# Held units ahead of the last gates, and the residual added on TensorE instead of loaded, in a hybrid attention and RG-LRU layer on eight cores

## The diff under test

The residual is no longer loaded. VectorE multiplies `x_own` by alpha in place in step (15, 2), and behind the gates of block 15 TensorE turns it back: 16 calls of `residual`, each with a 128 x 64 piece of `x_own` stationary and the 128 x 128 identity streaming, put alpha * x into the two banks of `own_bank`, alternately on partitions 0 to 63 and 64 to 127. The units of "out" then add to it. VectorE takes `bn_stats` straight from `own_bank`, and the first pass of the LayerNorm reads `own_bank` instead of z; the sum into z goes. Three held units move from ("T", 1) to (15, 1), ahead of ("rec", 15, 1): (15, 1) now holds three, (15, 3) five, ("T", 0) one, ("T", 1) four. The order of `STREAM` stays as it was; the slots of some units change: "out" 0 units 6 and 7 and "out" 1 unit 0 now take the ring slots of the three moved units, and the second eight slots of `raw_more`, which before went to these and the next five, go to the eight units behind them. The parameters and the host's preparation of `residual` go as well, and an unused tile keeps the place of `resid`.

```diff
--- before.py
+++ after.py
@@ -45,15 +45,15 @@
 EARLY = 7
 BEFORE += [(("rn", p), k) for p in range(2) for k in range(EARLY)]
 HELD = [(("rn", p), k) for p in range(2) for k in range(EARLY, KT - 2)]
-TAIL = {0: HELD[5:6], 1: HELD[6:-1], 2: [(("rn", 0), KT - 2), (("rn", 0), KT - 1)], 3: [HELD[-1], (("rn", 1), KT - 2)],
+TAIL = {0: HELD[8:9], 1: HELD[9:-1], 2: [(("rn", 0), KT - 2), (("rn", 0), KT - 1)], 3: [HELD[-1], (("rn", 1), KT - 2)],
         4: [(("rn", 1), KT - 1)] + [(("out", 0), k) for k in range(4)],
         5: [(("out", 0), k) for k in range(4, HK)] + [(("out", 1), k) for k in range(HK)],
         6: [(("out", 0), k) for k in range(HK, KT)], 7: [(("out", 1), k) for k in range(HK, KT)]}
 
 BATCHES = [(t, j) for t in range(1, KT - 1) for j in (1, 3)]
 BATCH = {b: BEFORE[len(BEFORE) * i // len(BATCHES):len(BEFORE) * (i + 1) // len(BATCHES)] for i, b in enumerate(BATCHES)}
-BATCH[KT - 1, 1] = []
-BATCH[KT - 1, 3] = HELD[:5]
+BATCH[KT - 1, 1] = HELD[:3]
+BATCH[KT - 1, 3] = HELD[3:8]
 STEPS = [("A", u) for u in range(XU)] + [(t, j) for t in range(1, KT) for j in range(4)] + [("T", i) for i in range(len(TAIL))]
 
 ATT = 3
@@ -168,7 +168,7 @@
         mixed = sb("mixed", [P, 2, CHUNK])
         mixed_t = sb("mixed_t", [P, KT, OWN])
         z = sb("z", [P, 2, CHUNK])
-        resid = sb("resid", [P, 2, CHUNK])
+        sb("rest_of_split_place", [P, 2, CHUNK])
 
         first_place = ExitStack()
         kv_hi = sb("kv_hi", [P, 2, UNIT], F32R, where=first_place)
@@ -373,8 +374,6 @@
                 for half in range(2):
                     pool.dma_start(ln_gb[OWN * half:OWN * half + OWN, n, :, :].rearrange("p a n -> p (a n)"),
                                    ln[n, half].partition_broadcast(OWN)).then_inc(last_landed, 16)
-            pool.wait_ge(items_done, DONE["rec", KT - 1, 1])
-            pool.dma_start(resid[:, :, :], residual).then_inc(last_landed, 16)
 
         @block.scalar
         def _(act):
@@ -715,13 +714,9 @@
                 dve.wait_ge(*read_of(("at", p)))
                 V.tensor_tensor(mixed[:, p, :], mixed[:, p, :], sig_ma[:, p, :], ALU.add).then_inc(mixed_ready, 1)
 
-            def residual_sum(p):
+            def sum_stats(p):
                 dve.wait_ge(items_done, DONE["own", ("out", p), KT - 1])
-                dve.wait_ge(last_landed, 80)
-                V.scalar_tensor_tensor(z[:, p, :], resid[:, p, :], ALPHA, own_bank[:, bank_turn(("out", p))[0], :], ALU.mult, ALU.add
-                                       ).then_inc(z_ready, 1)
-                dve.wait_ge(z_ready, p + 1)
-                V.bn_stats(stats[:, p, :], z[:, p, :]).then_inc(stats_ready, 1)
+                V.bn_stats(stats[:, p, :], own_bank[:, bank_turn(("out", p))[0], :]).then_inc(stats_ready, 1)
 
             V.memset(warm, 0.0).then_inc(zeros_ready, 1)
             V.memset(table_sb[BUCKETS:BUCKETS + 1, :], NEG_INF).then_inc(table_filled, 1)
@@ -769,6 +764,9 @@
                 elif j == 2 and c != "T":
                     if c + 1 < KT:
                         wx_low(c + 1, 0)
+                    else:
+                        dve.wait_ge(items_done, DONE["own", ("mr", 1), KT - 1])
+                        V.tensor_scalar(x_own[:, :, :], x_own[:, :, :], ALPHA, None, ALU.mult).then_inc(x_scaled, 1)
                     norm_square(c - 1)
                     if c == 1:
                         dve.wait_ge(k_turned, 1)
@@ -794,7 +792,7 @@
                 elif j in (3, 5):
                     merge(0 if j == 3 else 1)
                 elif j == 7:
-                    residual_sum(0)
+                    sum_stats(0)
 
                 for g in GROUPS:
                     if READ_AT.get(g) == step and g[0] == "q":
@@ -816,7 +814,7 @@
                     dve.wait_ge(gr_saved, 2)
                     dve.wait_ge(own_kept, EARLY)
                     V.tensor_tensor(h_own[:, 0:EARLY, :], h_own[:, 0:EARLY, :], g_rnn_t[:, 0:EARLY, :], ALU.mult).then_inc(branch_ready, 1)
-            residual_sum(1)
+            sum_stats(1)
 
             dve.wait_ge(stats_ready, 2)
             V.bn_aggr(moments[:, :], stats[:, :, :].rearrange("p a n -> p (a n)")).then_inc(mom_ready, 1)
@@ -826,8 +824,9 @@
             V.tensor_tensor(spread[:, 2:3], spread[:, 2:3], spread[:, 2:3], ALU.mult).then_inc(diff_sq, 1)
             dve.wait_ge(diff_sq, 1)
             V.scalar_tensor_tensor(spread[:, 3:4], spread[:, 1:2], LN_EPS, spread[:, 2:3], ALU.add, ALU.add).then_inc(var_ready, 1)
+            dve.wait_ge(last_landed, 64)
             for p in range(2):
-                V.scalar_tensor_tensor(z[:, p, :], z[:, p, :], spread[:, 0:1], ln_gb[:, 0, p, :], ALU.subtract, ALU.mult
+                V.scalar_tensor_tensor(z[:, p, :], own_bank[:, bank_turn(("out", p))[0], :], spread[:, 0:1], ln_gb[:, 0, p, :], ALU.subtract, ALU.mult
                                        ).then_inc(centred, 1)
             dve.wait_ge(std_ready, 1)
             V.reciprocal(spread[:, 6:7], spread[:, 5:6]).then_inc(rstd_ready, 1)
@@ -869,13 +868,22 @@
                              start=(u == 0), stop=(u == XU - 1))
                 return ins
 
+            def residual(p):
+
+
+                for k in (HK * p, HK * p + 4, HK * p + 1, HK * p + 5, HK * p + 2, HK * p + 6, HK * p + 3, HK * p + 7):
+                    n, b = k % HK // 4, k % 4
+                    mm(own_bank[OWN * n:OWN * n + OWN, bank_turn(("out", p))[0], b * P:b * P + P], x_own[:, k, :], ident[:, 0, :],
+                       start=(b == 0), stop=False)
+
             def own_unit(g, k, tokens):
+                kind = g[0]
                 pe.wait_ge(landed_sem(("own", g, k)), landed_count(("own", g, k)))
                 weights, bank = raw_of(("own", g, k)), bank_of(g)
                 last = GROUP_KS.get(g, KT) - 1
                 for n in range(2):
                     rows = slice(OWN * n, OWN * n + OWN)
-                    ins = mm(bank[rows], tokens[:, k, :], weights[:, CHUNK * n:CHUNK * n + CHUNK], start=(k == 0), stop=(k == last))
+                    ins = mm(bank[rows], tokens[:, k, :], weights[:, CHUNK * n:CHUNK * n + CHUNK], start=(k == 0 and kind != "out"), stop=(k == last))
                 ins.then_inc(items_done, 1)
 
             def recurrent_gates(t):
@@ -1028,6 +1036,10 @@
                     weigh_values(j // 2)
                 if step == ("T", 0):
                     recurrent_gates(KT - 1)
+                    pe.wait_ge(x_scaled, 1)
+                    for p in range(2):
+                        pe.wait_ge(*read_of(("mr", p)))
+                        residual(p)
 
             pe.wait_ge(mom_ready, 1)
             mm(misc[:, 0, 0:2], ident[:, 1, :], moments[:, :], start=True, stop=True)
...
```

More of the change, by code:

```diff
@@ L146, in hybrid_layer @@
 def hybrid_layer(nc, x_units, kv_units, wx_units, own_units, gate_units, chan, constants, one_hot,
-                 table, sinks, key_valid, keep, residual, ln, out):
+                 table, sinks, key_valid, keep, ln, out):
     with ExitStack() as ctx:
@@ L276, in hybrid_layer @@
         last_landed = sem("last_landed")
-        z_ready, stats_ready, mom_ready = sem("z_ready"), sem("stats_ready"), sem("mom_ready")
+        x_scaled = sem("x_scaled")
+        stats_ready, mom_ready = sem("stats_ready"), sem("mom_ready")
         mom_shared, mom_saved = sem("mom_shared"), sem("mom_saved")
@@ L1106 @@
     sinks_o = np.asarray(sinks)[0][heads[0] + heads[1]].reshape(2, PAIRS)
-    def halves(m):
-        return c(m.reshape(-1, 2, 2, CHUNK).transpose(2, 0, 1, 3).reshape(-1, 2, CHUNK))
     ln = c(np.stack([np.asarray(ln_g)[0], np.asarray(ln_b)[0]]).reshape(2, 2, 2, CHUNK).transpose(0, 2, 1, 3).reshape(2, 2, D // 2))
@@ L1123 @@
         in_maps.append({"x_units": x_units, **shared, "key_valid": key_valid, "keep": keep,
-                        "residual": halves(x[0, known - OWN:known]), "ln": ln})
+                        "ln": ln})
     nc = bacc.Bacc("TRN2", target_bir_lowering=False, num_devices=1)
```

## The program it belongs to

```python
def hybrid_layer(x, ...):                       # x: 1 x 512 x 2048, float32
    q, k, v, g_attn, x_rnn, g_rnn, m_attn, m_rnn = split(x @ w_in)
    attn = sliding_window_attention(q, k, v, sinks, rel_bias)
    y_attn = (attn * silu(g_attn)) @ w_attn_out
    h = rg_lru(causal_depthwise_conv(x_rnn, conv_w, conv_b), ...)
    y_rnn = (h * silu(g_rnn)) @ w_rnn_out
    mixed = sigmoid(m_attn) * y_attn + sigmoid(m_rnn) * y_rnn
    out = mixed @ w_out
    return layer_norm(DEEPNORM_ALPHA * x + out, ln_g, ln_b)
```

## Baseline

| | |
|---|---|
| median of the runs shown | 459.27 us (459.26, 459.27, 460.23) |
| profiled execution | 459.99 us |
| its span, slowest core (core 3) | 458.1 us |
| spans of the cores | 450.7 to 458.1 us |
| TensorE busy | 432.8 us, 94% |
| VectorE, ScalarE busy | 195.8 us, 211.1 us |
| moved by DMA on a core | 140.98 MB, mean 308 GB/s |

### Profiler output for the unedited kernel

The page is one execution under the profiler, slowest core; times in us unless marked ns, Lnnn a source line. Parts: engine busy times, 40 slices in busy tenths (PEclk is TensorE's granted clock), DMA queues, the critical chain, the costliest instruction groups (busy, mean ns, idle before and its releaser), DMA issues.

```text
span 458.1 us, 4959 instructions; the slowest of 8 cores (450.7 to 458.1 us)
## 1 busy us (share of the span) xinstructions
PE 432.8 (94%) x1884; PEld 240.0 (52%) x1884; DVE 195.8 (43%) x301; ACT 211.1 (46%) x276; POOL 9.4 (2%) x20
## 2 busy tenths in 40 slices
PE   6699979999999999999999999999999999989962
PEld 3355635655565666565555565655555656523311
DVE  3486635362565434262625252625252525541014
ACT  3464535454565443545454645554545554751000
POOL 4000100000000001000000000000000000000000
PEclk9999979999999999999999999999999999999996
DMA  7999999999999989999998999999999989999981
GB/s 177 276 351 290 295 323 333 332 343 318 327 328 325 312 300 267 272 383 343 333 332 317 308 301 303 336 291 325 320 308 306 325 301 309 333 346 324 323 325 48
DMA packets 41031, 140.98 MB, mean 308 GB/s; under 512 B 4741, under 2 KB 6965, under 8 KB 41008
## 3 DMA queue, kind: packets, MB, share of 16 engines
q1 hardware_dynamic: 39744, 136.86, 89.5%
q0 software_dynamic: 1264, 3.81, 4.3%
HBM read 139.08 MB, written 1.57 MB: 307 GB/s over the span
## 4 chain that ended last, share of the span: by engine, by line
PE 78%; DMA 15%; SPq 2%; ACT 2%; DVE 1%; issue 1%; DVEq 0%
PE own_bank L878 30%; PE xr_bank L851 13%; PE xr_bank L852 12%; PE xr_bank L853 12%; DMA raw<-own_units 7%; PE misc L878 5%; DMA raw_more<-own_units 4%; DMA raw<-x_units 4%; SPq L341 2%; PE gate_bank L889 2%; PE gate_bank L890 1%; PE gate_bank L891 1%; PE misc L918 1%; PE misc L940 0%; PE misc L896 0%
## 5 line engine op out<-in xcount | busy, mean ns | idle before, releaser
L878 PE MATMUL own_bank<-raw,x_own 128*64 128x512 f32 x512 | 116.3, 601 | 2.9 <-DMA raw<-own_units 2.9
L851 PE MATMUL xr_bank<-xt,wx_hi 128*128 128x512 f32 x256 | 105.6, 412 | 3.4 <-DVE wx_lo L556 2.0
L852 PE MATMUL xr_bank<-xt,wx_hi 128*128 128x512 f32 x256 | 101.4, 396 | 0.0
L853 PE MATMUL xr_bank<-xt,wx_lo 128*128 128x512 f32 x256 | 101.1, 395 | 0.0
L878 PEld LDWEIGHTS own_bank<-raw,x_own 128*64 128x64 f32 x512 | 34.6, 137 | 69.7 <-issue 65.8
L851 PEld LDWEIGHTS xr_bank<-xt,wx_hi 128*128 128x128 f32 x256 | 48.7, 190 | 42.3 <-issue 27.7
L571 DVE TENSOR_TENSOR wx_lo<-raw,wx_hi 128x1024 fp32r<-128x1024 f32 x31 | 37.9, 1223 | 53.9 <-ACT wx_hi L409 53.7
L579 DVE SCALAR_TENSOR_TENSOR xc<-xr_bank,chan_sb,xc 128x511 f32<-128x511 f32 (+2 forms) x48 | 35.9, 748 | 56.0 <-ACT xc L417 54.9
L853 PEld LDWEIGHTS xr_bank<-xt,wx_lo 128*128 128x128 f32 x256 | 48.8, 191 | 11.0
L852 PEld LDWEIGHTS xr_bank<-xt,wx_hi 128*128 128x128 f32 x256 | 48.9, 191 | 9.0
L436 ACT ACTIVATE rec<-gate_bank,chan_sb 128x512 f32<-128x512 f32 x16 | 11.0, 688 | 89.1 <-PE gate_bank L891 89.1
(11 more groups left out here) (147 smaller groups left out, 374.0 us busy)
## 6 DMA issues: line engine op xcount, KB each, us to landing
raw<-own_units SPq DMA_DIRECT2D x190, 512.0 KB, 9.8
raw<-wx_units SPq DMA_DIRECT2D x31, 512.0 KB, 10.6
raw_more<-own_units SPq DMA_DIRECT2D x18, 512.0 KB, 15.7
raw<-kv_units SPq DMA_DIRECT2D x8, 512.0 KB, 18.2
raw<-x_units SPq DMA_DIRECT2D x7, 512.0 KB, 18.2
gate_raw<-gate_units SPq DMA_DIRECT2D x16, 128.0 KB, 11.5
bias_rows<-g_rnn POOLq DMA_DIRECT2D x1, 1024.0 KB, 13.8
ln_gb<-ln POOLq DMA_DIRECT2D x4, 256.0 KB, 10.6
```

Of the source, the lines that this page charges most:

```text
L851: mm(bank, hi, xt[:, k, 0, :], start=(k == 0), stop=False)
L852: mm(bank, hi, xt[:, k, 1, :], start=False, stop=False)
L853: return mm(bank, lo, xt[:, k, 0, :], start=False, stop=(k == KT - 1))
L878: ins = mm(bank[rows], tokens[:, k, :], weights[:, CHUNK * n:CHUNK * n + CHUNK], start=(k == 0), stop=(k == last))
```

## Expected

The gapless train of loads bounds the kernel: -1.56 us for the load and -0.72 for the sum, the rest covered, make -2.28 us, so the median 459.27 becomes 457.0 us, range 456.2 to 457.9.

## On the chip

About level: a run takes 0.46% less time than it did.

| | before | after |
|---|---|---|
| median of 15 runs each | 459.27 us | 456.92 us |
| ratio, 95% interval | | 0.9954 [0.9936, 0.9972] |
| profiled execution | 459.99 us | 455.61 us |
| its slowest core, span | core 3, 458.1 us | core 6, 453.8 us |
| moved by DMA on a core | 140.98 MB | 140.46 MB |

The kernel became faster by 2.35 us, 0.5%; the forecast was 457.0 us. The interval of the ratio is 1.3 to 2.9 us. One profiled execution of each gives 4.3 us of span, nearly twice as much: the cores of the profiled execution before lie 7.4 us apart, and which of them is the slowest changes.

The account below looks back on a forecast made before the run.

Parts of the forecast that it names:

- The bound: Kernel's end: a gapless train of 512 KB loads sets it, with TensorE 6.7 us to spare before the change.
- The load that goes: Residual's 512 KB load inside the final train: removing it saves 1.56 us at 336 GB/s.
- Its lower bound: Removed load: saves nothing if the lagging DMA engine alone sets the end and doesn't get its share back.
- Its upper bound: Removed load: saves 1.56 us plus the lag of about 2 us, if this load causes the lag.
- The sum that goes: VectorE's sum into z after the last matmul: saves 0.72 us, nothing charged for reading `own_bank`.
- The scaling of `x_own`: VectorE pass ahead of a square: at most 1.22 us, where VectorE idles 2.04 us; covered.
- The moved units: Three units ahead of ("rec", 15, 1): block 15's gates start 2.65 us later, the train doesn't break, no cost.
- The residual's calls: 32 TensorE instructions behind block 15's gates: 2.9 us, bounds 1.9 and 14.8, covered by 4.5 us of waiting for `h_own`.
- Rival C: Clock drops in TensorE's wait for `h_own`: 6.8 us at half speed lose 3.4 us, giving 457.8 us; chance 0.04.
- Rival D: Residual's small calls don't overlap, take 14.8 us and make TensorE the bound: +5.4, 464.7 us; chance 0.05 with E.
- point of decision: Residual's calls show in the time only from 7.1 us on: 4.5 us of chain plus 2.6 us distance to train.

Follow-up runs that it names:

- e4: Changed kernel with the three held units not moved, back behind the last gates: mean core span 451.81 us, against 451.84 for the changed kernel.
- e9: Kernel before with only the three held units moved ahead of ("rec", 15, 1): mean core span 453.93 us, against 454.08 for before.
- e1: Changed kernel run again with no edit: mean core span 451.84 us, against 454.22 for the kernel before beside it.
- e11: Changed kernel run once more with no edit, on another occasion: mean core span 451.84 us, against 454.08 for the kernel before beside it.
- fourfold kernel: Changed kernel with the residual's 16 calls done four times: mean core span 452.25 us, against 454.12 for the kernel before beside it.

## Looking back

### Why the prediction was right, and where it was not

**The bound.** Right. The chain named a load issued 20.5 us ahead, and adding and removing loads moved the end as the train's rate said, and four loads far ahead of the train moved it by 0.39 us.

**The load that goes, 1.56 us.** Right: 1.51, 1.60 and 1.66 us in three ways. Its lower bound, that the lagging engine keeps its own end, is excluded. Its upper bound, that the lag goes with the load, isn't what happened: the share still falls to 0.04 ahead of the last unit, and one load out of the train brought 1.5 to 1.7 us and not 1.56 plus 2.

**The sum that goes, 0.72 us.** Right in the trace, and within the error of the run that takes it away alone. By the Trainium skill, "VectorE: DVE Perf Modes", section on the TRN2 errata, an operation with a PSUM source takes 120 cycles plus its elements where one with an SBUF source takes 58 plus its elements, an estimate of some 65 ns more for each of the three reads. The trace doesn't agree: the statistics went from 694 ns on z to 698 on `own_bank`, the first pass from 744 to 740.

**The scaling of `x_own`.** 0.69 us where 1.22 was the bound, in an idle time of VectorE, as said.

**The moved units, nothing.** Right on the time, shown from both sides (e4, e9). The gates started later relative to ("rec", 15, 0) (15.0 us behind the issues that it frees, 12.1 before), SyncE's issues moved as worked out, and the train didn't break.

**The residual's calls.** The term was mis-sized: 2.9 us were taken from the scores and 1.8 measured, just under the lower bound of 1.9. Columns streamed, not instructions, were the better scale: 55 ns for 128 columns here, 91 ns for the 192 of the scores. It changed nothing in the sum, since both lie inside the 4.5 us of cover, but it left 2.68 us of idle time instead of 1.6.

**Rival C.** Here a step failed. I had given the drop of the clock a chance of 0.04, because 1.85 us of idle time had passed at full clock. It came on six of eight cores, with idle 2.7 us. Its price on TensorE was 1.7 us (4.49 against 2.80 us in the chain), not 3.4, as the lower level held 3.4 us and not the 6.8 of the earlier trace rows. And it did not move the end to 457.8: on the slowest core TensorE's last unit could have started at 419.89 + 27 x 0.854 = 442.9, 2.3 us ahead of its load. On cores 4 and 7 it took the cover away, and they end on TensorE. So the sentence that the loads are the bound holds for six of the eight cores of this execution, for five in e1 and for eight in e11.

**Rival D.** Its mechanism was right, its price for the 16 calls eight times too high (14.8 us against 1.8). Its point of decision, 7.1 us of calls before it shows, held on cores 4 to 7, where 7.2 us cost nothing; on cores 0 to 3, at a granted clock of 0.81, the cover that it counted on was not there.

**The forecast's own luck.** 456.92 against 457.0 is closer than the method is: the interval of the result is 1.6 us wide.

### What to carry to other kernels

When the chain ends on a load that was issued long ago, look at the DMA share ahead of it: in a train without gaps, here at 336 GB/s, each 512 KB costs 1.6 us, whoever waits for it, while here four of them over 200 us earlier, where TensorE sets the pace, cost 0.4 us together. Work moved from such a train to an engine with spare time is free up to that engine's distance to the train, and this distance can be read off in advance: the units that follow, times their unhindered spacing. Reckon the slack core by core, and at the clock that each core is granted: what covers an edit on one core at full clock may be gone on another.

### What the runs showed of the hardware that was not expected

- A wait of 2.68 us on TensorE was followed by the lower clock on 18 of 24 cores (three profiled executions of the changed kernel, six, seven and five of eight) and not on the others, with the same program and the same wait; a wait of 1.85 us in the kernel before was not on any, 4.43 us was followed by slowed units on all eight (3.2 to 3.7 us for two units instead of 1.94).
- The 16 DMA engines don't end the train together: on the slowest core the share falls from 0.68 to 0.07 before and from 0.29 to 0.04 after, in the last two stretches of 2 us, so that the last pieces come from about one engine. Which it is and why it lags was not tried.
- On cores 0 to 3 of one chip the granted clock of the fourfold kernel stood at 0.81 behind 415 us, with cores 4 to 7 at 1.00 in the same execution; what brings it on was not tried.
- Reading a bank of PSUM cost VectorE no more than reading SBUF in the two passes that were changed from one to the other, 4 ns either way.
